# Down-projection order, opening order and identity products changed in an eight-core decoder-layer kernel

**Profile.** One profiled execution on the slowest core, in us unless ns is written; L12 is line 12 of the kernel. 1 busy time (PEld: TensorE's weight loads), 2 busy tenths in 40 slices (PEclk: granted clock), 3 DMA queues, 4 the chain that ended last, 5 costly groups with the idle time before them and its releaser, 6 DMA issues. The chain is left out here.

```text
span 1107.6 us, 16742 instructions; the slowest of 8 cores (1072.6 to 1107.6 us)
## 1 busy us (share of the span) xinstructions
PE 1055.1 (95%) x4742; PEld 858.0 (77%) x4742; DVE 788.7 (71%) x1184; ACT 514.8 (46%) x880; POOL 327.1 (30%) x283
## 2 busy tenths in 40 slices
PE   4999999999999999989999999799999999979997
PEld 2778888888888888868888888699996557868886
DVE  4898676676767667587556878764745559888897
ACT  4563323332332323233563345453575546768875
POOL 0007564645546465200221000000000312524442
PEclk9999999999999999988888899899999899988887
DMA  8917565655656556495998420247331106499970
GB/s 261 317 38 236 171 177 151 171 162 143 183 150 172 153 152 191 126 321 180 268 279 216 141 85 1 55 105 225 103 114 34 40 1 229 126 294 322 320 249 20
DMA packets 86563, 184.99 MB, mean 167 GB/s; under 512 B 14381, under 2 KB 27069, under 8 KB 85450
## 3 DMA queue, kind: packets, MB, share of 16 engines
q1 hardware_dynamic: 75066, 148.24, 45.2%
q0 software_dynamic: 11408, 35.69, 11.3%
HBM read 169.37 MB, written 12.60 MB: 164 GB/s over the span
## 5 line engine op out<-in xcount | busy, mean ns | idle before, releaser
L705 PE MATMUL ffn_banks<-ffn1S_blends,ffn1A_t_hi 128*128 128x512 f32 x640 | 201.0, 395 | 0.0
L705 PE MATMUL ffn_banks<-ffn1S_blends,ffn1A_b_hi 128*128 128x512 f32 x480 | 150.8, 395 | 1.8 <-ACT ffn1A_silu L774 1.8
L705 PEld LDWEIGHTS ffn_banks<-ffn1S_blends,ffn1A_t_hi 128*128 128x128 f32 x640 | 120.0, 188 | 29.2
L705 PE MATMUL ffn_banks<-ffn1S_blends,ffn1A_t_lo 128*128 128x512 f32 x320 | 126.4, 395 | 0.0
L596 ACT ACTIVATE ffn1A_t_hi<-ffn1A_t 128x512 fp32r<-128x512 f32 x80 | 50.4, 632 | 145.3 <-POOL ffn1A_t L583 106.6
L705 PEld LDWEIGHTS ffn_banks<-ffn1S_blends,ffn1A_b_hi 128*128 128x128 f32 x480 | 90.0, 188 | 24.0 <-issue 2.2
L1289 DVE SCALAR_TENSOR_TENSOR late_ada<-late_ada,late_silu_row 128x1024 f32<-128x1024 f32 x56 | 108.2, 1931 | 0.0
L705 PE MATMUL ffn_banks<-ffn1S_blends,ffn1A_b_lo 128*128 128x512 f32 x240 | 94.8, 395 | 0.0
L756 DVE TENSOR_TENSOR ffn1A_u<-ffn1A_u,ffn_banks 128x512 f32<-128x512 f32 x60 | 41.0, 684 | 57.5 <-PE ffn_banks L705 57.3
L961 PE MATMUL ffn_banks<-ffn1B_d_hi 128*128 128x512 f32 x188 | 78.7, 418 | 0.1
L961 PE MATMUL ffn_banks<-ffn1B_d_lo,ffn1B_d_hi 128*128 128x512 f32 x188 | 78.6, 418 | 0.0
(11 more groups left out here) (493 smaller groups left out, 2599.5 us busy)
## 6 DMA issues: line engine op xcount, KB each, us to landing
late_ada<-in_w_late POOLq DMA_DIRECT2D x56, 512.0 KB, 5.0
ffn1E_early_room<-in_w_early SPq DMA_DIRECT2D x8, 1024.0 KB, 18.8
ffn_raw_g<-in_ffn_gu SPq DMA_DIRECT2D x12, 512.0 KB, 7.0
ffn_raw_u<-in_ffn_gu SPq DMA_DIRECT2D x12, 512.0 KB, 7.9
over_values_slot<-in_ffn_wg SPq DMA_DIRECT2D x3, 2048.0 KB, 12.3
hidden<-ffn1A_c SPq DMA_DIRECT2D x22, 256.0 KB, 3.1
hidden<-ffn1A_u SPq DMA_DIRECT2D x22, 256.0 KB, 2.0
ffn1R_pair<-hidden POOLq DMA_DIRECT2D x22, 256.0 KB, 7.3
```

The costliest lines, as they stand in the source:

```text
L705: last = pe.matmul(out, b[w][:, cols], u[a][:, c, :], start=(not joins and c == 0 and m == 0), stop=(c == KC - 1 and m == 2), skip_group_c ...
```

**Old kernel.**

| what | value |
|---|---|
| time, median of 3 | 1102.41 us (1100.45 to 1103.43) |
| profiled execution, its own time | 1109.16 us |
| span of its slowest core (core 3) | 1107.6 us |
| span and mean granted clock, core 5 | 1082.9 us, 0.965 |
| TensorE busy on core 3 | 1055.1 us (95%) |
| VectorE busy on core 3 | 788.7 us (71%) |
| ScalarE busy on core 3 | 514.8 us (46%) |
| DMA share of 16 engines, core 3, 460 to 500 us | 0.90 |
| DMA share, core 3, 15 to 50 us | 1.00 to 1.01 |

**Task.**

```python
def layer_norm(x, g, b): ...          # mean and variance over the last axis, EPS = 1e-5
def swiglu(u, wg, wu, wd):
    return (jax.nn.silu(u @ wg) * (u @ wu)) @ wd
...
mod = jax.nn.silu(c) @ w_ada + b_ada
sh1, sc1, g1, sh2, sc2, g2, sh3, sc3, g3 = jnp.split(mod, 9, axis=-1)
u = x * (1.0 + sc1) + sh1
x = layer_norm(ALPHA * x + 0.5 * (1.0 + g1) * swiglu(u, ffn1_wg, ffn1_wu, ffn1_wd), ln_g[0], ln_b[0])
u = x * (1.0 + sc2) + sh2
h = u @ w_in                          # queries, keys, values, latents
y = jnp.concatenate([nsa_mixer(...), mla_mixer(...)], axis=-1) @ w_out
x = layer_norm(ALPHA * x + (1.0 + g2) * y, ln_g[1], ln_b[1])
u = x * (1.0 + sc3) + sh3
x = layer_norm(ALPHA * x + 0.5 * (1.0 + g3) * swiglu(u, ffn2_wg, ffn2_wu, ffn2_wd), ln_g[2], ln_b[2])
```

**Patch.** It sets LAG from 3 to 6, so the down list opens with six P1 steps (it opened with three), and the pairs P1 are exhausted earlier: P7 of pairs 5 to 10 then stand in a row (before: pairs 8 to 10). The number of slots stays 12, of which SLOTS_SOON = 3 are filled early as before; the pair transfers follow LAG in `fill_ahead`. In the opening, the first modulating weights come in two transfers, the modulate products of step 2 are made before three sums, and the order of some splits of chunk 2 is changed. Identity products: 28 after the last down step, 6 before output chunk 10, 25 (before 14) before the second normalisation, 10 (before 14) at the start of the input projection. ScalarE makes a one-column Identity activation at the start of `project_in`.

```diff
-WARM_NORM = 14
-WARM_IN = 14
+WARM_NORM = 25
+WARM_IN = 10
+WARM_OUT = 6
+WARM_LAST = 28
+WARM_CHUNK = 10
...
-LAG = 3
+LAG = 6
 STEP = [(P1, j) for j in range(LAG)]
 for j in range(PAIRS):
     STEP += [(P7, j)] + [(P1, j + LAG)] * (j + LAG < PAIRS)
...
-SLOTS_AHEAD = 9
+SLOTS_SOON, SLOTS_AHEAD = 3, 9
...
+FIRST_SPLIT = ("b11", "t2", "b21", "b22", "t3", "t1", "t4")
...
+            if n == 0:
+                sp.dma_start(early_w[0][:, 0, :], w_early[0, :, 0, :]).then_inc(first_w_in, 16)
+                sp.dma_start(early_w[0][:, 1, :], w_early[0, :, 1, :]).then_inc(w_in[0], 16)
+            else:
+                sp.dma_start(early_w[n], w_early[n]).then_inc(w_in[n % EARLY_RING], 16)
...
-                for n in range(LAG):
+                for n in range(SLOTS_SOON):
                     ffn.fill(sp, n)
         sp.wait_ge(weighed, count)
-        for n in range(LAG, SLOTS_AHEAD):
+        for n in range(SLOTS_SOON, SLOTS_AHEAD):
             ffn.fill(sp, n)
...
+        for v in range(EARLY):
+            modulate(2, v)
         for make in (ffn.make_s3, ffn.make_s1, ffn.make_s2):
             make(dve, uf, 0)
-        for v in range(EARLY):
-            modulate(2, v)
...
-        for w in FIRST[1:4]:
-            ffn.split_weight(dve, 2, w)
+        ffn.split_weight(dve, 2, "t2")
         for name in ("s3", "s2"):
             ffn.split_blend(dve, uf, name, KC - 1)
+        for w in ("b21", "b22"):
+            ffn.split_weight(dve, 2, w)
...
         ffn.last_steps(pe)
+        pe.wait_ge(ffn.taken, TAKEN[P2] + 4)
+        keep_clock(pe, ffn.banks[:, 0, :], ident, WARM_LAST)
...
+            act.activation(turn.u[:, 0, 0:1], ident[:, 0:1], ACT.Identity, scale=ident[:, 0:1], bias=ident[:, 1:2]).then_inc(table_ready, 1)
+            act.wait_ge(table_ready, 1)
             act.wait_ge(folded, 2)
...
         for q in range(len(MULTIPLY_AFTER), len(OUT_CHUNKS)):
+            if q == WARM_CHUNK:
+                keep_clock(pe, turn_ps[:, 1, :], ident, WARM_OUT)
             ring.project_out(pe, q)
```

More of the change, by code:

```diff
@@ L396, in split_no @@
 def split_no(f, w):
-    return split_all(f - 1) + (FIRST if f == 2 else WEIGHTS).index(w) + 1
+    return split_all(f - 1) + (FIRST_SPLIT if f == 2 else WEIGHTS).index(w) + 1
 def rounded_no(f, w):
-    return len(PLAIN) * f + PLAIN.index(w) + 1 if f < 2 else 2 * len(PLAIN) + split_no(f, w)
+    return len(PLAIN) * f + PLAIN.index(w) + 1 if f < 2 else 2 * len(PLAIN) + split_all(f - 1) + (FIRST if f == 2 else WEIGHTS).index(w) + 1
 def raw_place(f):
@@ L1093, in feed_forward_first @@
     cols_in, x_in, table_in = s.sem("cols_in"), [s.sem(f"x_in{m}") for m in range(EARLY_RING)], s.sem("table_in")
-    w_in = [s.sem(f"w_in{m}") for m in range(EARLY_RING)]
+    w_in, first_w_in = [s.sem(f"w_in{m}") for m in range(EARLY_RING)], s.sem("first_w_in")
     filled, silu_ready, cols_ready = s.sem("filled"), s.sem("silu_ready"), s.sem("cols_ready")
@@ L1112, in weights @@
                 sp.wait_ge(w_in[n % EARLY_RING], 16 * (n // EARLY_RING))
-            sp.dma_start(early_w[n], w_early[n]).then_inc(w_in[n % EARLY_RING], 16)
+            if n == 0:
[3 more added lines that the diff above has]
+                sp.dma_start(early_w[n], w_early[n]).then_inc(w_in[n % EARLY_RING], 16)
         def tokens(n):
@@ L1268, in modulate @@
         def modulate(n, v):
-            if v == 0:
+            if n == 0 and v == 0:
+                dve.wait_ge(first_w_in, 16)
+            else:
                 dve.wait_ge(w_in[n % EARLY_RING], 16 * (n // EARLY_RING + 1))
@@ L1487, in project_in @@
         used, row_done, taken, roped, eps_set = (s.sem(x) for x in ("used", "row_done", "taken", "roped", "eps_set"))
-        cleared = s.sem("cleared")
+        cleared, table_ready = s.sem("cleared"), s.sem("table_ready")
         @block.gpsimd
```

**Forecast.** TensorE, busy 95% of the span, was taken to set the end, so only its waits count. Gains of about 9 us and a loss of 17 us: 1102.4 - 9 + 17 = 1110 us, 8 times in 10 between 1095 and 1122.

**Outcome.** New time over old: 1.0085, so slower.

| | kernel before | changed kernel |
|---|---|---|
| time, median of 5 | 1102.41 us | 1110.69 us |
| ratio to before, 95% interval | 1 | 1.0085 (1.0066 to 1.0104) |
| span of the slowest core in the profile | 1107.6 us | 1106.5 us |
| TensorE busy on that core | 1055.1 us (95%) | 1052.9 us (95%) |
| VectorE busy | 788.7 us (71%) | 794.8 us (72%) |

The change makes the kernel slower, by 0.85%.

A forecast was written before the change was run, and what follows sets the result against it.

The forecast's parts named there:

- The ring of steps 16 to 21: First down projection: steps 16 to 21 chain one transfer round each, 5.3 us plus three blends, 7.4 us against 2.7 us.
- The cause of the ring: Six P7 steps in a row: twelve slots too few; each blend frees the slot and, by SyncE's order, the next pair transfer.
- the slots are too few: Row of six P7 steps: twelve slots do not suffice; step 17's slot is free only after the blend of step 16.
- Loss of 17 us in waits: Row of P7 steps: the last four links cost TensorE about 4.7 us each, less what is left of VectorE's lead: 17 us.
- four waits of 4.7 us: Last four links of the chain in the row of P7 steps: each costs TensorE about 4.7 us.
- Gain of 2.7 us for the first P7 wait: First P7 operand in the down projection: three more P1 steps fill TensorE's 2.7 us wait, and it goes.
- Gain of 5 us at the two waits that identity products fill, table included: Before input projection (7.5 us) and second normalisation (2.7 us): waits stay, clock held; with the early table 5 us together.
- The early table: ScalarE's table asked for early: counted within the 5 us gained at the input projection and second normalisation together.
- Gain of 1 us in the opening: Opening of the kernel, bound by transfers: a gain of 1 us.

**Why the prediction was right.**

The forecast was 1110 us, slower; measured were 1110.69 us and a ratio of 1.0085 (1.0066 to 1.0104).

The main cause of the outcome is a ring between SyncE and VectorE in the first down projection. A step of the kind P1 leaves its operands in a buffer, a slot, which the P7 step of the same pair reads once more in its blends on VectorE; only then can SyncE fill the slot again. With six P1 steps ahead (LAG 6), six P7 steps stand in a row, and the transfer of the second operand buffer (`pair`) of each kept its old spacing of two places in SyncE's order. It then stood behind the filling of a slot that only the blend before it frees. Each blend waited for a whole round of transfers, and TensorE stood still four times, 13.8 us in all on its slowest core. The runs that follow were made on a second and a third chip, each with the kernel before beside it. The kernel before with LAG 6 alone had a ratio of 1.0112 (second chip); with the pair transfers moved to the place of their own step as well, 0.9954 (third chip). In the full change that move left 0.5 us of these waits or none (second chip), against 11.3 us without it (third chip). With LAG back at 3 and all else of the change kept the ratio was 0.9937.

Point by point:

- **The ring of steps 16 to 21, one round 5.3 us plus three blends, 7.4 us.** Right in kind, and in size for two of four rounds. The blends started 9.2, 7.6, 7.3 and 9.4 us apart on the first chip; from the first issue of a round to the next blend it was 5.2, 5.3 and 7.3 us in the last three. Why some rounds took 2 us more is not shown.
- **The cause of the ring.** It was said to be both that twelve slots are too few and that the pair transfer stands behind the slot in order. The runs separate the two: with the pairs moved the slots still made VectorE wait 1.6 to 1.9 us three times, which its lead covered. The order of the pairs is what cost; "the slots are too few" was too strong.
- **Loss of 17 us in waits.** The sum is right (16.8 us of stage on the third chip: 229.1 us for the changed kernel against 212.3 us with LAG 6 and the pairs moved), its make-up is not: the step that failed is that four waits of 4.7 us carry all of it. The four were 3.2, 2.9, 4.8 and 2.9 us on one core of the first chip, 13.8 us in all, and 11.3 us on one of the third; the remainder is products at a lower clock. The prediction priced no clock there. After the wait of 4.8 us the first product took 0.76 us, where most take 0.39 us, and the granted clock averaged 0.73 over the 20 us around it, between its levels of 1.2 and 2.4 GHz.
- **Gain of 2.7 us for the first P7 wait.** Right in kind, somewhat low in size: with everything else of the change the stage took 216.0 us with LAG 3 and 212.5 us with LAG 6 and the pairs moved (second chip), 3.5 us. The wait differs by core, 0.7 to 4.7 us in the kernel before. With LAG 6 and moved pairs in the kernel before, the whole kernel gained 0.46% (0.24 to 0.68%), about 5 us.
- **Gain of 5 us at the two waits that identity products fill, table included.** Too high: about 1.5 us on the way to the input projection and about 1.5 us after the second normalisation, read from stages of two kernels whose whole times don't differ beyond their intervals. The early table had no visible share.
- **Gain of 1 us in the opening.** Low: the first down product starts 2.3 us earlier (462.5 against 464.8 us; on the third chip 462.7 against 465.1 us).

By the measured terms: 2.3 + 3.0 + 3.5 = 8.8 us gained, 16.8 us lost, a net loss of 8.0 us; measured were 8.3 us by the medians and 0.85% or 9.4 us by the ratio. So the direction and the ring were foreseen, but that the forecast met the median to within 1 us is luck: the waits were priced too high, the lower clock at nothing, and the errors of the gains cancelled as well.

What stays open: in the profile of the changed kernel on the first chip the granted clock stayed low for 80 to 100 us after the row of waits, on all eight cores (on core 4 it was 0.81 from 560 to 610 us, on core 0 0.82 to 0.90 from 540 to 620 us), and its down projection took 240.2 us. On the second and third chip like waits were followed by a clock of 1.00, and the stage took 231.4 us (LAG 6 alone) and 229.1 us (the changed kernel). The kernel before ran at 0.81 from 500 to 620 us as well, on two cores of the first chip, with no row of waits, while the other two cores of the same die were at 1.00. Whether the waits bring such a stretch on was not tried.

**What to carry to other kernels.**

When steps are taken ahead in a list, look at every transfer whose place is computed from the old rhythm: in a queue that issues in order, one that stands behind a wait for a buffer inherits that wait. For each step write down which earlier work frees its buffers, how many steps lie between, and compare this distance times the time of a step with a whole round of transfer and consumer (here 7.3 us or more against 2.7 us a step). A wait off the critical engine costs nothing while its lead lasts; a ring of such waits eats the lead step by step and then shows on the bottleneck.

**What the runs showed of the hardware.**

Identity products bridge a wait. In the kernel before, core 5 stood still for 7.5 us ahead of the input projection; its granted clock fell to 0.50, that is 1.2 GHz, and stayed there until about 693 us, 5 us after products began again. Core 5 of the kernel before, the twelve turns that open the input projection and a window behind them (columns as above):

```profile
688.11 2.79 PE L175 MATMUL in_turn_tp<-all_ident,early_x 128*128 128x128 f32 x12 [7.54 <-PEq L127]
...
690.00:692.00 2.00, 2.00 (x12) 2.00 (x11) 0.00 (x0) 1.90 (x4) 0.00 (x0) 0.50 0.89 249
```

With 56 products of the identity (28 calls) in that gap the clock stayed at 1.00. Core 4 of the changed kernel:

```profile
708.09 6.41 PE L149 MATMUL ffn_banks<-all_ident 128*128 128x128 f32 x56
...
715.76 1.28 ACT L1705 ACT_TABLE_LOAD   x1 [0.28 <-PEq L130]
715.79 1.50 PE L178 MATMUL in_turn_tp<-all_ident,early_x 128*128 128x128 f32 x12 [1.29 <-PEq L130]
717.05 0.39 ACT L1705 ACTIVATE in_early_turn_home<-all_ident 128x1 f32<-128x1 f32 x1
...
720.90 0.41 PE L1939 MATMUL in_acc<-mix_in_w_hi,mix_in_u_hi 128*128 128x384 f32 x1 [1.37 <-DVE mix_in_w_lo L1807]
```

The same twelve turns took 2.79 us on core 5 of before and 1.50 us here. The whole stage gained about 1.5 us, hardly more than these turns; its end, the first product of the input projection, now waits 1.37 us for a split of VectorE. The table load takes 1.28 us here; the Trainium skill, page ScalarE: Activation LUTs, section "What ACT_TABLE_LOAD costs", gives about 1283 ns for the load itself, and this trace agrees.
